# A weight ring of four whole matrices in place of nine half matrices

## The chip, the core and the metric

The kernel runs on one core of one Trainium2 chip. The core has a matmul engine (TensorE, PE in the profile; its weight loads are listed as PEld), a vector engine (DVE), a scalar engine (ACT), a GpSimd engine (POOL) and a sync engine (SyncE, SP), which here issues most DMAs. Sixteen DMA engines move data between the chip's memory and the core's on-chip memory of 128 partitions. The metric is the time of one execution in microseconds (us), less is better.

## The reference

One encoder block on 1024 tokens of 1024 floats: attention in two head groups, and then a feed-forward part in which each token goes to 4 of 32 experts. The change touches the second part alone. In float32:

```python
D_MODEL, SEQ, N_EXPERTS, TOP_K, D_FF = 1024, 1024, 32, 4, 1024

def clamped_swiglu(g, u):
    g = jnp.minimum(g, SWIGLU_LIMIT)
    u = jnp.clip(u, -SWIGLU_LIMIT, SWIGLU_LIMIT)
    return (u + 1.0) * (g * jax.nn.sigmoid(SWIGLU_ALPHA * g))

def moe_ffn(h, router_w, router_b, w_gate, b_gate, w_up, b_up, w_down, b_down):
    logits = jnp.dot(h, router_w) + router_b
    top_logit, top_idx = lax.top_k(logits, TOP_K)
    gate = jax.nn.softmax(top_logit, axis=-1)
    ...
    def expert_block(args):
        xb, e = args
        g = xb @ w_gate[e] + b_gate[e]
        u = xb @ w_up[e] + b_up[e]
        return clamped_swiglu(g, u) @ w_down[e] + b_down[e]
    # each expert's rows are scaled by their gate and added to their tokens' rows
```

Each expert has three matrices of 1024 x 1024 floats (4.19 MB each): gate, up and down. All 32 experts' matrices are read once, 403 MB in all.

## The kernel before

Attention, its output projection and the router take the first 860 us. Then `experts` runs 32 turns, one expert each, the fullest first. A turn handles 128 token rows and, in the first 15 turns, a few more: `WIDTHS` gives 176 down to 130 rows for turns 0 to 14 (wide turns) and 128 for turns 15 to 31 (narrow turns).

What PE does in a turn `at`: `gate_up` computes gate and up in eight steps f of 128 hidden columns, each step 8 matmuls for gate and 8 for up, with the weights as the stationary operand. Then `transpose_x` transposes the next turn's x rows, and `down` runs 16 matmuls (`ya_bank`, line 1693), and in a wide turn a second set for the rows over 128 (`yb_bank`, line 1706). Then the next `gate_up` begins. A matmul in float32 is two passes, which is why 128 matmuls of a turn stand as 256 in a timeline.

VectorE and ScalarE follow each step of gate/up (bias, clamp, sigmoid, product, into `hidden`), VectorE adds the down bias (`bias_rows`) and copies the transposed x (`x_copies`). GpSimd's queue runs in the order add results of turn b to the output by an indirect DMA, wait for it, read the table of turn b + 2 (`fetch`), gather its x rows.

The weights go through `ring`, which has `RING` = 9 slots of 2 MB; a turn takes `CHUNKS` = 6 of them in a fixed rotation (`ring_slot`, line 1216). Pieces 0 to 3 are gate and up, left half of the columns first (gate 0, up 0, gate 1, up 1); pieces 4 and 5 are the upper and the lower half of down's rows. SyncE issues all loads in this order (lines 1361 to 1369), the bias row of down (`load_bias`) behind piece 3, and ahead of each load waits until the slot's last piece was used (`wait_free`, line 1335): a half of gate or up is free after four steps of its turn's gate/up, half a down matrix by `d_half` or when down ends (both halves when `yb` ends in a wide turn). PE waits in `wait_weights` (line 1661) on one semaphore for each slot: twice for two pieces in gate/up (steps 0 and 4), and twice in down.

So the ring holds one turn and a half. A load of a gate or up half writes 2 KB runs (512 floats of a row), one of down 4 KB runs.

Of the kernel before, what the change touches and what calls it, by code (L numbers as in the profile page):

```python
# [24 lines left out]
P = 128  # L25
D = 1024
# [5 lines left out]
DC = D // P  # L32
# [19 lines left out]
LEFT_W = 128  # L52
LEFT = SEQ * TOPK // LEFT_W + E
ROUNDS = -(-SEQ // LEFT_W)
RING = 9
CHUNKS = 6
WMAX = 192
HF = FF // 2
LIMIT, ALPHA = 7.0, 1.702
# [1159 lines left out]
def experts(nc, io, keep):  # L1219
# [6 lines left out]

    with ExitStack() as ctx:
        m = Mem(nc, ctx)
        ring = m.sb("ring", [P, RING, DC, HF])
        bias_cur = m.sb("bias_cur", [P, 2 * FC])  # L1230
        masks = m.sb("masks", [P, 2, TURNS])
        tab = m.sb("tab", [P, 2, 2], U32)
# [69 lines left out]
        g_sig_ready = m.sem("g_sig_ready")  # L1302
        hidden_zero = m.sem("hidden_zero")
        hidden_ready = m.sem("hidden_ready")
        d_half = m.sem("d_half")
        ya_done = m.sem("ya_done")
        yb_done = m.sem("yb_done")
        y_out = m.sem("y_out")
# [6 lines left out]

        def down_part(at, c):

            return ring[:, ring_slot(at, 4 + c)].rearrange("p k n -> p (k n)").rearrange("p (k n) -> p k n", n=D)

        with nc.Block() as block:  # L1320

            @block.sync
            def _(sp):
                def load(at, c, e):
                    s = ring_slot(at, c)
                    if c < 4:
                        half, which = divmod(c, 2)
                        src = io[("w_gate", "w_up")[which]][bass.ds(e, 1), :, half * HF:(half + 1) * HF]
                        dst = ring[:, s]
                    else:  # L1330
                        src = io["w_down"][bass.ds(e, 1), (c - 4) * HF:(c - 3) * HF, :]
                        dst = down_part(at, c - 4)
                    sp.dma_start(dst, src.rearrange("one (k p) n -> p (one k) n", p=P)).then_inc(w_here[s], 16)

                def wait_free(at, c):
                    if c < 4:
                        sp.wait_ge(gu_done, at * FC + 4 * (c // 2 + 1))
                    elif wide(at):
                        sp.wait_ge(yb_done, wides(at) + 1)
                    elif c == 4:  # L1340
                        sp.wait_ge(d_half, at - wides(at) + 1)
                    else:
                        sp.wait_ge(ya_done, at + 1)

                def load_bias(b, at, e):
                    if at >= 2:
                        sp.wait_ge(biased, 2 * at - 2)
                        if wides(at - 1):
                            sp.wait_ge(biased_b, wides(at - 1))
                    sp.dma_start(b_row[:, at % 2, :], io["b_down"][bass.ds(e, 1), :].rearrange("one d -> (one d)")  # L1350
                                 .partition_broadcast(P)).then_inc(b_here[at % 2], 16)
                    if wide(at):
                        n = parts(WIDTHS[at])
                        q, c = P // n, D // n
                        for j in range(n):
                            sp.dma_start(b_more[j * q:(j + 1) * q, at % 2, 0:c],
                                         io["b_down"][bass.ds(e, 1), j * c:(j + 1) * c].rearrange("one d -> (one d)")
                                         .partition_broadcast(q)).then_inc(b_here[at % 2], 16)

                sp.dma_start(masks[:], io["masks"]).then_inc(masks_in, 16)  # L1360
                for at in range(TURNS):
                    e = sp.value_load(keep["owner_i"][0:1, at:at + 1], min_val=0, max_val=E - 1)
                    for c in range(CHUNKS):
                        q = at * CHUNKS + c
                        if q >= RING:
                            wait_free(*divmod(q - RING, CHUNKS))
                        load(at, c, e)
                        if c == 3:
                            load_bias(at, at, e)
                sp.wait_ge(left_ready, 1)  # L1370
                left = sp.value_load(left_n[0:1, 0:1], min_val=0, max_val=LEFT)
                with sp.If(0 < left):
                    with sp.Fori(0, LEFT) as j:
                        b = sp.snap(j)
                        e = sp.value_load(left_owner[0:1, bass.ds(b, 1)], min_val=0, max_val=E - 1)
                        with sp.If(b < left):
                            sp.wait_ge(biased, b * 2 + 2 * TURNS)
                            for c in range(CHUNKS):
                                load(TURNS, c, e)
                            sp.dma_start(b_row[:, 0, :], io["b_down"][bass.ds(e, 1), :].rearrange("one d -> (one d)")  # L1380
                                         .partition_broadcast(P)).then_inc(b_here[0], 16)
                        sp.nop()
                    sp.nop()
# [257 lines left out]
            def _(pe):  # L1641
# [23 lines left out]
                def gate_up(b, at, width, more):  # L1665
                    pe.wait_ge(x_out, b * 2 + 2)
                    if wide(at):
                        pe.wait_ge(xb_out, wides(at) + 1)
                    for f in range(FC):
                        half, c = divmod(f, FC // 2)  # L1670
                        if c == 0:
                            wait_weights(at, 2 * half, more)
                            wait_weights(at, 2 * half + 1, more)
                        if at or f >= 2:
                            pe.wait_ge(gu_read, b * FC + (f - 1))
                        for i in range(2):
                            w = ring[:, ring_slot(at, 2 * half + i)]
                            for k in range(DC):
                                last = nc.tensor.matmul(gu_bank[:, f % 2, i * 256:i * 256 + width],  # L1679
                                                        w[:, k, c * P:(c + 1) * P], xT[:, k, 0:width],  # L1680
                                                        start=(k == 0), stop=(k == DC - 1))
                        last.then_inc(gu_done, 1)

                def down(b, at, more):
                    if at:
                        pe.wait_ge(biased, b * 2)
                    for k in range(FC):
                        if k % 4 == 0:
                            wait_weights(at, 4 + k // 4, more)
                        w = down_part(at, k // 4)  # L1690
                        pe.wait_ge(hidden_ready, b * FC + (k + 1))
                        for h in range(2):
                            last = nc.tensor.matmul(ya_bank[:, h, :], hidden[:, k, 0:P], w[:, k % 4, h * 512:(h + 1) * 512],  # L1693
                                                    start=(k == 0), stop=(k == FC - 1))
                        if k == 3 and not wide(at) and at < TURNS:
                            last.then_inc(d_half, 1)
                    last.then_inc(ya_done, 1)
                    if wide(at):
                        if wides(at):
# [156 lines left out]
```

## Time and profile before

| | us |
|---|---|
| median of the runs | 2403.13 (2403.08 to 2403.88, 3 runs) |
| the profiled execution | 2413.96 |
| its span, first to last instruction | 2412.2 |
| PE's first gate/up matmul | 893.74 |
| PE busy in the span | 2273.2 (94%) |

The profile shows one execution. It took 10.8 us longer than the median; durations are taken from it, and a change found in it is applied to the median. The granted clock is the share of TensorE's full 2.4 GHz that the throttle gave: 1.00, or 0.50 (1.2 GHz). A row of a stretch gives its bounds, its length, the busy time (and count) of PE, PEld, DVE, ACT and POOL, the granted clock, the DMA share and GB/s. A DMA share is the mean busy share of the 16 engines (slightly over 1 where packets overlap). A releaser is what ended a wait, inferred from semaphores.

### The profile page before, as it was taken

How to read it: one execution, taken by the hardware profiler on the slowest of the kernel's cores; microseconds unless marked ns; L12 is line 12 of the kernel's file. 1: busy time of each engine (PE TensorE's matmuls, PEld its weight loads, DVE VectorE, ACT ScalarE, POOL GpSimd, SP SyncE). 2: the span in 40 equal slices, each digit the busy share in tenths (PEclk: the TensorE clock that was granted, in tenths of full speed). 3: DMA queues.
4: the chain of work that ended last, by engine and by line, in shares of the span. 5: the costliest groups of instructions: out<-in, count | busy, mean ns of one | idle time of the engine just before them, and what ended most of it. 6: DMA issues, size and time to landing. Idle time of an engine off the chain costs nothing.

```text
span 2412.2 us, 36916 instructions
## 1 busy us (share of the span) xinstructions
PE 2273.2 (94%) x15252; PEld 1706.2 (71%) x15252; DVE 778.6 (32%) x2243; ACT 459.0 (19%) x1148; POOL 218.0 (9%) x249
## 2 busy tenths in 40 slices
PE   6999399999999849999999999999999999999997
PEld 3554266666666547788877887788788787887875
DVE  3555244444444422222222222222222222222221
ACT  2333144344444300000000000000010000100000
POOL 0000000000000020111111121111000000000000
PEclk9999599999999959999999999999999999999999
DMA  4000500000000059778887899889989989899881
GB/s 153 24 4 1 159 1 10 27 27 27 27 28 19 27 201 359 249 267 272 293 297 269 291 313 315 282 294 321 341 309 337 346 310 338 313 332 345 308 306 18
DMA packets 204777, 492.25 MB, mean 204 GB/s; under 512 B 17312, under 2 KB 21184, under 8 KB 204432
## 3 DMA queue, kind: packets, MB, share of 16 engines
q1 hardware_dynamic: 181888, 449.27, 50.9%
q0 software_dynamic: 16080, 38.27, 6.9%
q10 hardware_dynamic: 6640, 2.31, 0.4%
q8 instruction: 123, 2.02, 0.3%
q14 instruction: 46, 0.38, 0.0%
HBM read 464.59 MB, written 29.82 MB: 205 GB/s over the span
## 4 chain that ended last, share of the span: by engine, by line
PE 62%; DMA 1%; issue 0%; POOL 0%; DVE 0%; ACT 0%; POOLq 0%; ACTq 0%
PE gu_bank L1679 40%; PE ya_bank L1693 18%; PE yb_bank L1706 3%; PE xa_bank L1649 1%; PE xb_bank L1657 0%; DMA x_rows<-ffn_rows,tab 0%; DMA tab_b<-slot_table 0%; DMA masks<-in_masks 0%; POOL out_y L1433 0%; ACT y_rows L1503 0%; POOLq L1413 0%; DVE y_rows L1561 0%; DVE xT L1577 0%; POOL tab_b L1397 0%; ACTq L1515 0%
## 5 line engine op out<-in xcount | busy, mean ns | idle before, releaser
L1679 PEld LDWEIGHTS gu_bank<-xT,ring 128*128 128x128 f32 x8192 | 965.0, 191 | 15.7 <-issue 15.7
L1679 PE MATMUL gu_bank<-xT,ring 128*128 128x128 f32 (+10 forms) x8192 | 968.5, 281 | 1.0 <-DVE xT L1577 1.0
L1693 PE MATMUL ya_bank<-ring,hidden 128*128 128x512 f32 x1024 | 446.2, 594 | 0.0
L1693 PEld LDWEIGHTS ya_bank<-ring,hidden 128*128 128x128 f32 x1024 | 192.0, 190 | 230.0 <-issue 225.5
L1538 DVE TENSOR_SCALAR g_in<-gu_bank,bias_cur 128x128 f32<-128x128 f32 (+10 forms) x256 | 92.1, 360 | 684.5 <-PE gu_bank L1679 684.5
L1497 ACT ACTIVATE sig<-g_in 128x128 f32<-128x128 f32 (+10 forms) x256 | 81.0, 317 | 876.8 <-DVE g_in L1538 876.8
L1561 DVE TENSOR_TENSOR y_rows<-ya_bank,b_row 128x512 f32<-128x512 f32 x64 | 41.2, 686 | 383.2 <-PE ya_bank L1693 383.2
L484 PE MATMUL proj_bank<-w_in_sb,normT 128*128 128x512 f32 (+3 forms) x432 | 150.0, 501 | 13.7 <-DVE w_in_sb L369 12.9
L1040 PE MATMUL score_bank<-mla_kT,mla_qT 96*128 96x512 f32 x256 | 138.2, 667 | 0.0
L1433 POOL DMA_INDIRECT out_y<-y_rows,tab x32 | 51.8, 1620 | 952.8 <-ACT y_rows L1503 952.8
L1503 ACT ACTIVATE y_rows<-y_rows,tab 128x512 f32<-128x512 f32 x64 | 42.7, 714 | 478.2 <-DVE y_rows L1561 478.2
L484 PEld LDWEIGHTS proj_bank<-w_in_sb,normT 128*128 128x128 f32 (+1 forms) x432 | 70.9, 182 | 82.6 <-issue 79.1
L952 DVE TENSOR_REDUCE real_max<-score_bank 128x1 f32<-128x1024 f32 x64 | 78.3, 1224 | 119.4 <-PE score_bank L1040 119.2
L1161 PE MATMUL score_bank<-w_out_sb,mixedT 128*128 128x512 f32 x256 | 112.0, 595 | 1.6 <-issue 1.6
L797 ACT COPY probsT<-act_bank 128x512 f32<-128x512 f32 (+2 forms) x96 | 51.9, 541 | 247.3 <-PE act_bank L1063 201.4
L1161 PEld LDWEIGHTS score_bank<-w_out_sb,mixedT 128*128 128x128 f32 x256 | 48.0, 190 | 60.4 <-issue 60.4
L1541 DVE TENSOR_SCALAR u_in<-gu_bank,bias_cur 128x128 f32<-128x128 f32 (+10 forms) x256 | 89.8, 351 | 0.0
L1063 PEld LDWEIGHTS act_bank<-ident_sb,probs 128*128 128x128 f32 x256 | 33.3, 150 | 72.0 <-ACT probs L810 47.0
L776 POOL DMA_INDIRECT slot_table<-pair,slot_i x32 | 31.4, 981 | 573.8 <-DVE slot_i L917 566.5
L1550 DVE SCALAR_TENSOR_TENSOR hidden<-u_in,g_sig 128x128 f32<-128x128 f32 (+10 forms) x256 | 76.8, 300 | 8.8
L1040 PEld LDWEIGHTS score_bank<-mla_kT,mla_qT 96*128 96x128 f32 x256 | 47.8, 205 | 44.6 <-issue 44.6
L1063 PE MATMUL act_bank<-ident_sb,probs 128*128 128x128 f32 x256 | 42.4, 291 | 34.6 <-ACT probs L810 34.5
(245 smaller groups left out, 1809.5 us busy)
## 6 DMA issues: line engine op xcount, KB each, us to landing
ring<-in_w_gate SPq DMA_DIRECT2D x64, 2048.0 KB, 13.1
ring<-in_w_up SPq DMA_DIRECT2D x64, 2048.0 KB, 11.1
ring<-in_w_down SPq DMA_DIRECT2D x64, 2048.0 KB, 13.5
b_row<-in_b_down SPq DMA_DIRECT2D x32, 512.0 KB, 10.1
w_in_sb<-in_w_in SPq DMA_DIRECT2D x8, 592.0 KB, 8.9
xt<-in_x SPq DMA_DIRECT2D x8, 512.0 KB, 3.9
resid<-in_x SPq DMA_DIRECT2D x8, 512.0 KB, 4.3
out_y<-resid SPq DMA_DIRECT2D x8, 512.0 KB, 2.6
```

Source lines behind the costliest of these rows:

```text
L484: last = nc.tensor.matmul(proj_bank[0:n, part, 0:c1 - c0], normT[:, t % 2, k, 0:n], w_in[:, k, c0:c1], start=(k == 0), stop=(k == DC - 1))
L952: link(v.tensor_reduce(real_max[:, n % 2:n % 2 + 1], score_bank[:, j % 2, :], AX.X, ALU.max))
L1040: last = nc.tensor.matmul(bank[:, half * 512:(half + 1) * 512], mla_qT[:, i, cols(t)], mla_kT[:, i, half * 512:(half + 1) * 512], start=Tr ...
L1063: last = nc.tensor.transpose(bank[:, k * P:(k + 1) * P], probs[:, n % 2, (4 * g + k) * P:(4 * g + k + 1) * P], ident[:])
L1161: last = nc.tensor.matmul(score_bank[:, j % 2, half * 512:(half + 1) * 512], mixedT[:, k, :], w_out[:, k, half * 512:(half + 1) * 512], st ...
L1497: nc.scalar.activation(sig[:, f % 2, 0:width], g_in[:, f % 2, 0:width], ACT.Sigmoid, scale=ALPHA)\
L1538: v.tensor_scalar(g_in[:, f % 2, 0:width], gu_bank[:, f % 2, 0:width], bias_cur[:, f:f + 1], LIMIT, ALU.add, ALU.min).then_inc(g_ready, 1)
L1541: v.tensor_scalar(u_in[:, f % 2, 0:width], gu_bank[:, f % 2, 256:256 + width], bias_cur[:, FC + f:FC + f + 1], 1.0 + LIMIT, ALU.add, ALU.min)\
L1550: v.scalar_tensor_tensor(hidden[:, s, 0:width], u_in[:, s % 2, 0:width], 1.0 - LIMIT, g_sig[:, s % 2, 0:width], ALU.max, ALU.mult).then_in ...
L1679: last = nc.tensor.matmul(gu_bank[:, f % 2, i * 256:i * 256 + width], w[:, k, c * P:(c + 1) * P], xT[:, k, 0:width], start=(k == 0), stop= ...
L1693: last = nc.tensor.matmul(ya_bank[:, h, :], hidden[:, k, 0:P], w[:, k % 4, h * 512:(h + 1) * 512], start=(k == 0), stop=(k == FC - 1))
L1706: last = nc.tensor.matmul(yb_bank[j * q:(j + 1) * q, 0:c], hidden[:, k, P:P + q], w[:, k % 4, j * c:(j + 1) * c], start=(k == 0), stop=(k ...
```

## The change

The ring becomes four slots of 4 MB, and each load brings one whole matrix: a turn takes three slots (gate, up, down), so the ring holds one turn and a third. A load has runs of 4 KB. A slot of gate or up is free when all eight steps of gate/up are done, one of down when down ends (when `yb` ends in a wide turn). PE waits for gate and up at step 0 and for down at its first step. The signal `d_half` goes. The bias row now stands behind up.

```diff
--- before.py
+++ after.py
@@ -52,8 +52,8 @@
 LEFT_W = 128
 LEFT = SEQ * TOPK // LEFT_W + E
 ROUNDS = -(-SEQ // LEFT_W)
-RING = 9
-CHUNKS = 6
+RING = 4
+CHUNKS = 3
 WMAX = 192
 HF = FF // 2
 LIMIT, ALPHA = 7.0, 1.702
@@ -1226,7 +1226,7 @@
 
     with ExitStack() as ctx:
         m = Mem(nc, ctx)
-        ring = m.sb("ring", [P, RING, DC, HF])
+        ring = m.sb("ring", [P, RING, DC, FF])
         bias_cur = m.sb("bias_cur", [P, 2 * FC])
         masks = m.sb("masks", [P, 2, TURNS])
         tab = m.sb("tab", [P, 2, 2], U32)
@@ -1302,7 +1302,6 @@
         g_sig_ready = m.sem("g_sig_ready")
         hidden_zero = m.sem("hidden_zero")
         hidden_ready = m.sem("hidden_ready")
-        d_half = m.sem("d_half")
         ya_done = m.sem("ya_done")
         yb_done = m.sem("yb_done")
         y_out = m.sem("y_out")
@@ -1315,7 +1314,7 @@
 
         def down_part(at, c):
 
-            return ring[:, ring_slot(at, 4 + c)].rearrange("p k n -> p (k n)").rearrange("p (k n) -> p k n", n=D)
+            return ring[:, ring_slot(at, 2), 4 * c:4 * c + 4, :]
 
         with nc.Block() as block:
 
@@ -1323,22 +1322,14 @@
             def _(sp):
                 def load(at, c, e):
                     s = ring_slot(at, c)
-                    if c < 4:
-                        half, which = divmod(c, 2)
-                        src = io[("w_gate", "w_up")[which]][bass.ds(e, 1), :, half * HF:(half + 1) * HF]
-                        dst = ring[:, s]
-                    else:
-                        src = io["w_down"][bass.ds(e, 1), (c - 4) * HF:(c - 3) * HF, :]
-                        dst = down_part(at, c - 4)
-                    sp.dma_start(dst, src.rearrange("one (k p) n -> p (one k) n", p=P)).then_inc(w_here[s], 16)
+                    src = io[("w_gate", "w_up", "w_down")[c]][bass.ds(e, 1), :, :]
+                    sp.dma_start(ring[:, s], src.rearrange("one (k p) n -> p (one k) n", p=P)).then_inc(w_here[s], 16)
 
                 def wait_free(at, c):
-                    if c < 4:
-                        sp.wait_ge(gu_done, at * FC + 4 * (c // 2 + 1))
+                    if c < 2:
+                        sp.wait_ge(gu_done, at * FC + FC)
                     elif wide(at):
                         sp.wait_ge(yb_done, wides(at) + 1)
-                    elif c == 4:
-                        sp.wait_ge(d_half, at - wides(at) + 1)
                     else:
                         sp.wait_ge(ya_done, at + 1)
 
@@ -1365,7 +1356,7 @@
                         if q >= RING:
                             wait_free(*divmod(q - RING, CHUNKS))
                         load(at, c, e)
-                        if c == 3:
+                        if c == 1:
                             load_bias(at, at, e)
                 sp.wait_ge(left_ready, 1)
                 left = sp.value_load(left_n[0:1, 0:1], min_val=0, max_val=LEFT)
@@ -1667,17 +1658,16 @@
                     if wide(at):
                         pe.wait_ge(xb_out, wides(at) + 1)
                     for f in range(FC):
-                        half, c = divmod(f, FC // 2)
-                        if c == 0:
-                            wait_weights(at, 2 * half, more)
-                            wait_weights(at, 2 * half + 1, more)
+                        if f == 0:
+                            wait_weights(at, 0, more)
+                            wait_weights(at, 1, more)
                         if at or f >= 2:
                             pe.wait_ge(gu_read, b * FC + (f - 1))
                         for i in range(2):
-                            w = ring[:, ring_slot(at, 2 * half + i)]
+                            w = ring[:, ring_slot(at, i)]
                             for k in range(DC):
                                 last = nc.tensor.matmul(gu_bank[:, f % 2, i * 256:i * 256 + width],
-                                                        w[:, k, c * P:(c + 1) * P], xT[:, k, 0:width],
+                                                        w[:, k, f * P:(f + 1) * P], xT[:, k, 0:width],
                                                         start=(k == 0), stop=(k == DC - 1))
                         last.then_inc(gu_done, 1)
 
@@ -1685,15 +1675,13 @@
                     if at:
                         pe.wait_ge(biased, b * 2)
                     for k in range(FC):
-                        if k % 4 == 0:
-                            wait_weights(at, 4 + k // 4, more)
+                        if k == 0:
+                            wait_weights(at, 2, more)
                         w = down_part(at, k // 4)
                         pe.wait_ge(hidden_ready, b * FC + (k + 1))
                         for h in range(2):
                             last = nc.tensor.matmul(ya_bank[:, h, :], hidden[:, k, 0:P], w[:, k % 4, h * 512:(h + 1) * 512],
                                                     start=(k == 0), stop=(k == FC - 1))
-                        if k == 3 and not wide(at) and at < TURNS:
-                            last.then_inc(d_half, 1)
                     last.then_inc(ya_done, 1)
                     if wide(at):
                         if wides(at):
```

With four slots, gate of a turn takes the slot of the down matrix two turns back, up that of the last turn's gate, and down that of the last turn's up. SyncE's queue in the last narrow turn, before (halves are told apart by their order; an ISA row with a wait holds the wait of the load behind it):

```order
L1333 ISA [waits gu_done]
L1333 DMA ring<-in_w_gate 128x8x512
L1333 DMA ring<-in_w_up 128x8x512 [waits d_half]
L1333 ISA [waits ya_done]
L1333 DMA ring<-in_w_gate 128x8x512
L1333 DMA ring<-in_w_up 128x8x512 [waits gu_done]
L1350 ISA [waits biased_b,biased_e]
L1350 DMA b_row<-in_b_down 128x1024
L1333 DMA ring<-in_w_down 128x4x1024 [waits gu_done]
L1333 ISA [waits gu_done]
L1333 DMA ring<-in_w_down 128x4x1024
```

and after:

```order
L1326 ISA [waits ya_done]
L1326 DMA ring<-in_w_gate 128x8x1024
L1326 DMA ring<-in_w_up 128x8x1024 [waits gu_done]
L1341 ISA [waits biased_b,biased_e]
L1341 DMA b_row<-in_b_down 128x1024
L1326 DMA ring<-in_w_down 128x8x1024 [waits gu_done]
```

Six loads have become three, up stands behind a wait for the whole gate/up stage of the turn before, and the bias row and down stand behind up.

The same queue at the start of the expert stage, where no slot has to be waited for, before:

```order
L1333 ISA
L1333 DMA ring<-in_w_gate 128x8x512
L1333 DMA ring<-in_w_up 128x8x512
L1333 ISA
L1333 DMA ring<-in_w_gate 128x8x512
L1333 DMA ring<-in_w_up 128x8x512
L1350 ISA
L1350 DMA b_row<-in_b_down 128x1024
```

and after:

```order
L1326 ISA
L1326 DMA ring<-in_w_gate 128x8x1024
L1326 DMA ring<-in_w_up 128x8x1024
L1341 ISA
L1341 DMA b_row<-in_b_down 128x1024
```

Before, PE's first matmuls need the first two loads of 2 MB; after, the first two of 4 MB, which are the bytes of before's first four.

## Rows read from the trace of the kernel before

**Rows 1.** The page: engines' busy time, and the chain that ended last.

```profile
PE 2273.2 (94%) x15252; PEld 1706.2 (71%) x15252; DVE 778.6 (32%) x2243; ACT 459.0 (19%) x1148; POOL 218.0 (9%) x249
...
PE 62%; DMA 1%; issue 0%; POOL 0%; DVE 0%; ACT 0%; POOLq 0%; ACTq 0%
```

**Rows 2.** PE's waits from 893.9 us on: who <- releaser, total, times, longest.

```profile
PE gu_bank L1679 <- DVE xT L1577: 1.0, 1, 1.0
```

**Rows 3.** Stretches of the expert stage: bounds, length, engines' busy time, clock, DMA.

```profile
904.00:911.00 7.00, 7.00 (x49) 7.00 (x48) 1.30 (x4) 0.35 (x1) 0.00 (x0) 1.00 1.01 404
2075.00:2081.00 6.00, 6.00 (x56) 6.00 (x55) 1.19 (x5) 0.31 (x1) 0.00 (x0) 1.00 1.03 410
2088.00:2094.00 6.00, 6.00 (x15) 2.66 (x14) 0.00 (x0) 0.00 (x0) 0.00 (x0) 1.00 1.04 387
893.80:899.70 5.90, 5.90 (x20) 5.90 (x21) 0.17 (x1) 0.00 (x0) 1.81 (x2) 0.50 1.04 400
899.90:935.10 35.20, 35.20 (x239) 35.19 (x238) 8.49 (x26) 2.45 (x7) 0.00 (x0) 1.00 1.04 374
2052.10:2095.30 43.20, 43.20 (x297) 35.54 (x296) 11.36 (x37) 3.81 (x10) 3.25 (x3) 1.00 0.92 329
```

**Rows 4.** Timeline of PE at the start: begin, us, what, count [idle before, releaser].

```profile
889.80 1.97 PE L1649 MATMUL xa_bank<-ident_sb,x_rows 128*128 128x128 f32 x8 [7.02 <-DMA x_rows<-ffn_rows,tab]
...
893.74 41.40 PE L1679 MATMUL gu_bank<-xT,ring 128*128 128x176 f32 x256 [0.96 <-DVE xT L1577]
```

**Rows 5.** Timeline of SyncE: issues of weight loads in several stretches.

```profile
871.41 0.42 SPq L1333 DMA_DIRECT2D ring<-in_w_gate  x1
...
876.66 5.24 SPq L1333 DMA_DIRECT2D ring<-in_w_up  x1
...
994.42 0.39 SPq L1333 DMA_DIRECT2D ring<-in_w_down  x1
...
1208.61 0.39 SPq L1333 DMA_DIRECT2D ring<-in_w_down  x1
...
2081.04 0.37 SPq L1333 DMA_DIRECT2D ring<-in_w_down  x1
```

**Rows 6.** DMA issues alone in short windows: count, KB each, us to landing.

```profile
ring<-in_w_up SPq DMA_DIRECT2D x1, 2048.0 KB, 22.6
...
ring<-in_w_down SPq DMA_DIRECT2D x1, 2048.0 KB, 7.9
...
ring<-in_w_down SPq DMA_DIRECT2D x1, 2048.0 KB, 9.1
...
x_rows<-ffn_rows,tab POOLq DMA_INDIRECT x1, 7.9
...
x_rows<-ffn_rows,tab POOLq DMA_INDIRECT x1, 8.8
```

**Rows 7.** Timeline of PE over a wide and a narrow turn's edge.

```profile
1549.26 1.04 PE L1649 MATMUL xa_bank<-ident_sb,x_rows 128*128 128x128 f32 x8
...
1568.33 13.88 PE L1679 MATMUL gu_bank<-xT,ring 128*128 128x132 f32 x121
...
2052.13 28.75 PE L1679 MATMUL gu_bank<-xT,ring 128*128 128x128 f32 x256
2080.71 1.04 PE L1649 MATMUL xa_bank<-ident_sb,x_rows 128*128 128x128 f32 x8
...
2095.32 14.90 PE L1679 MATMUL gu_bank<-xT,ring 128*128 128x128 f32 x132
```

**Rows 8.** Timeline of GpSimd: gathers of x rows of turns 1, 13 and 25.

```profile
893.57 1.06 POOL L1401 DMA_INDIRECT x_rows<-ffn_rows,tab  x1 [7.29 <-PE xb_bank L1657]
...
1540.27 1.11 POOL L1401 DMA_INDIRECT x_rows<-ffn_rows,tab  x1 [6.55 <-DMA tab_b<-slot_table]
...
2067.68 1.04 POOL L1401 DMA_INDIRECT x_rows<-ffn_rows,tab  x1 [1.66 <-DMA tab<-slot_table]
```

## The prediction

> **What bounds the kernel now.** I first read the busy table and the chain of the page: TensorE (PE) is busy 94% of the span, and the chain that ended last is PE's for 62% of it [rows 1]. Then I asked what PE waited for from its first expert matmul to the end of the span: one wait, 1.0 us, on VectorE's copy of x [rows 2]. So from 893.74 us on PE never stands still, and no weight piece is ever late for it; and the granted clock is 1.00 behind 899.9 us [rows 3]. The DMA engines are the next resource: over one narrow turn PE is busy 43.20 us of 43.20 and they 0.92 [rows 3]. The kernel before is bound by PE, with a weight stream that keeps up. A change to that stream can therefore gain nothing in steady state; it can only cost where it makes PE wait. I looked for such places at the start, where the ring is empty, and at each turn's edge, where the ring is smallest.
>
> **The start.** Before, PE's first gate and up matmuls need two 2 MB pieces. They were long there when x came: the x rows landed, PE transposed at 889.80 and began at 893.74, released by VectorE [rows 4]. After, it needs two whole matrices, 8.39 MB, which are the same bytes that before's first four loads bring, from the same issue time (871.41) and behind nothing. The fourth of those loads was issued at 876.66 and landed 22.6 us later, at 899.26 [rows 5, 6]; x rows and tables that shared the engines are in that figure. After, the packets are 4 KB long (whole rows of 1024 floats) where they were 2 KB. The down matrix has had 4 KB packets all along: windows in which only these run moved 404 and 410 GB/s, a window of 2 KB packets 387 [rows 3]. So 8.39 MB take 20.5 us at 410 in place of 21.7 at 387, and the landing moves from 899.26 to 898.0. PE then begins at about 898.1: **4.3 us later** than 893.74. Bounds: with no neighbours' traffic at all the landing is 7.9 us for the first 2 MB [rows 6] and 15.3 us for the other 6.29 MB at 410, which is 894.6, a cost of 0.9; with no saving by packets (899.3), and the x rows of turn 1 (168 rows of 4 KB, 1.7 us at 404 GB/s, issued at 893.57 [rows 8]) all ahead of the last packets, it is 7.2. I take 4.3, since it differs from a measured landing by one small term. Nothing hides it: x is ready at 893.7, and PE has no other work there.
>
> The clock moves with it. PE ran at the lower level (granted 0.50, 1.2 GHz) from 893.8 to 899.7: 20 matmuls in 5.9 us, where the next 35.2 us at full clock had 239, or 40 in 5.9 [rows 3]. So the slow level cost 3.0 us. After, PE stands idle for 5 us longer and then starts the same unbroken run; I let the rise move along and count nothing. If the rise keeps its place at 899.8, only 1.7 us are slow and 2.1 come back; if it takes twice as long, 3.0 are added.
>
> **The turn's edge.** The new ring holds a turn and a third. A gate matrix takes the slot of the down matrix two turns back; up and down take those of the last turn's gate and up, and both are free only when the last matmul of that turn's gate/up stage is done (call this moment T). So up is loaded between T and the start of the next gate/up. SP's order is up, the bias row, down, next gate; behind the new wait for T stand this turn's bias row and down, and PE waits for up first.
>
> In a narrow turn T is 2052.13 + 28.75 = 2080.88, and the next gate/up begins at 2095.32, after transposes and down: 14.44 us [rows 7]. How soon does up land? Before has a load released at just this moment: half a down matrix, issued at 2081.04, 0.16 after T [rows 5]. Such a half landed 7.9 us after its issue when the queue was empty (the one at 994.42), and the one issued at 1208.61 landed after 9.1 [rows 5, 6]. Up is twice that; the second 2.10 MB in 4 KB packets at 404 GB/s take 5.2 us. So 0.16 + 7.9 + 5.2 = 13.3 us after T, **1.1 us before it is needed: cost zero**. The cover is PE's transposes and down, which already run there. Upper bound: a start of 9.1 and the 387 GB/s of 2 KB packets (5.4) give 14.7, late by 0.22 us at each of the 16 edges behind a narrow turn, 3.5 us in all. Below zero it can't go, as PE waits for nothing there now. In a wide turn the gap is longer, from about 1549.4 (the transposes start at 1549.26) to 1568.33, 18.9 us [rows 7], and 5.6 us are spare.
>
> The others have more room. The bias row (0.52 MB, 1.3 us) and down follow up and land about 13.3 + 1.3 + 10.4 = 25 us after T; down is needed at 14.4 + 28.8, 43 us after T. The next gate waits for the end of this turn's down, which is 14.4 us after T, when the queue still has down to bring; it is needed a whole turn later. All must be over by the next T, or up stands behind it: the engines' share of 0.92 in 43.20 us is 39.7 us of work, less 0.9 saved by longer packets, so 38.8 us, and 4.4 us are left. The x gather keeps its place (2067.68, landed 7.9 later, 5 us ahead of PE's transposes at 2080.71) [rows 6 to 8].
>
> **The rest.** PE loses three waits per turn, and spent no time at any of them [rows 2]. The removed half-way signal of down released only SP. Half as many weight DMAs mean less work for SP, on which nobody waits. All zero.
>
> **Sum.** 4.3 + 0 + 0. The profiled execution (2413.96 us, span 2412.2) should become 2418.3; the median of the runs is 10.8 us below it, and 2403.13 + 4.3 is **2407.4**. Some 0.2% (4.8 us) is the least that a measurement of this kernel can tell from no change, and the forecast lies just inside.
>
> **Rivals.** (1) Up comes late in narrow turns. It decides at 14.28 us from issue to landing, and each microsecond beyond costs 16. Half a microsecond gives 8.0 + 4.3, **2415.4**, slower. For it: the 9.1 row, and that sixteen DMA engines must all finish. Against: 1.1 us of room by the usual row.
> (2) A long stream runs slower than the down windows show. Of the 7.9 us 2.7 are not transfer, so up has 14.44 − 0.16 − 2.7 = 11.6 us, and PE stalls below 362 GB/s; at 350 up takes 12.0 (16 × 0.4 = 6.4) and the start 24.0 in place of 20.5 (3.5): **2417.3**. The rows, 404 and 410 over 6 and 7 us, are far from it [rows 3]. The Trainium skill has a rule that would bring it about: "DMA: Bandwidth & Descriptors", Specifications, gives a core a limit of about 358 GB/s from HBM, and the section "Where 436 GB/s comes from" says that this side binds. By that figure up would take 11.7 us and the time would be an estimated 2412; this trace disagrees by its 410.
> (3) The x gather gets late in wide turns. At 1540.27 it landed in 8.8 us, 0.2 us ahead of PE's transposes at 1549.26 [rows 6 to 8]. If 4 KB weight packets slow it by 1 us in the eight turns of width 140 to 132, 8 + 4.3 give 2415.4. Against: after the change the queue should run empty in the last part of such a stage, just when the gather runs.
> (4) The start is cheaper, the clock's rise keeping its place: 4.3 − 2.1, **2405.3**.
>
> **How the numbers follow.** Forecast 0.72; (1) 0.12; (2) 0.03; (3) 0.04; (4) 0.07; a gain that I see no row for 0.02. The forecast itself spreads over 0.9 to 7.2 at the start and has some two thirds below 4.8 us, so within 0.2% holds 0.49 + 0.07, about 0.56; slower is the rest of it, 0.23, with (1) to (3), 0.42; faster 0.02. The range goes from 2404.5, below rival (4), to 2413, which takes in late starts and the 3.5 us bound of the edge, and leaves out about 2 in 10.
>
> **What would show it.** PE's gate/up beginning near 898.1, released by the DMA of the up matrix, with no other wait on weights; narrow turns still 43.19 us apart; up landing some 13.1 us after its issue; a DMA queue that is empty before each T. A list of PE's waits with the up matrix in it sixteen times would make the forecast wrong, as would a first start before 896 or behind 900.

## The result, and the profile after

| | before | after |
|---|---|---|
| median of the runs, us | 2403.13 (2400.53 to 2403.88, 7 runs) | 2410.86 (2407.25 to 2413.58, 7 runs) |
| ratio, 95% interval | | 1.0032 [1.0019, 1.0044] |
| the profiled execution, us | 2413.96 | 2413.58 |
| its span, us | 2412.2 | 2411.8 |
| masks' load issued (the expert stage's first DMA) | 870.03 | 865.23 |
| first weight load issued | 871.41 | 866.61 |
| PE's first gate/up matmul | 893.74 | 894.50 |
| end of the last gate/up | 2383.23 | 2382.88 |

The changed kernel is slower by 7.7 us of the medians, 4.6 to 10.6 by the interval. That is inside the stated range of 2404.5 to 2413, and on the side "slower by over 0.2%", to which the prediction gave 0.42, less than the 0.56 for a difference within 0.2%.

The two profiled executions last the same, and a reader who stops there would see no cost. The reason is the stage ahead of the experts, which the change doesn't touch: it ended 4.8 us sooner in the profiled execution of after. So both traces have to be read from the first weight load on: 1511.8 us to the end of the last gate/up before (871.41 to 2383.23), 1516.3 after (866.61 to 2382.88). The change costs 4.5 us there in these two executions.

Where they lie: PE's waits from 890 us to the end of the span, in the profile after (who, releaser: total, times, longest), against the one wait of 1.0 us on VectorE in [rows 2]:

```profile
PE gu_bank L1669 <- DMA ring<-in_w_up: 5.3, 1, 5.3
```

The timeline of PE and of SyncE at the start, after; the rows of before are in [rows 4, 5]:

```profile
886.17 1.97 PE L1640 MATMUL xa_bank<-ident_sb,x_rows 128*128 128x128 f32 x8 [8.54 <-DMA x_rows<-ffn_rows,tab]
888.07 1.09 PE L1648 MATMUL xb_bank<-ident_sb,x_rows 48*128 48x48 f32 x8
894.50 40.28 PE L1669 MATMUL gu_bank<-xT,ring 128*128 128x176 f32 x256 [5.35 <-DMA ring<-in_w_up]
```

```profile
865.23 0.34 SPq L1351 DMA_DIRECT2D masks<-in_masks  x1
866.61 0.42 SPq L1326 DMA_DIRECT2D ring<-in_w_gate  x1
867.16 0.65 SPq L1326 DMA_DIRECT2D ring<-in_w_up  x1
```

x is transposed by 889.2, and then PE stands for 5.35 us until the whole up matrix has landed. The chain of waits of after has the same load directly ahead of PE's first gate/up stage (start, length, what):

```profile
867.16 27.21 DMA ring<-in_w_up
894.37 0.14 issue
894.50 40.28 PE gu_bank L1669 x256
```

From there on nothing is late. The last gate/up stage, before and after:

```profile
2354.48 28.75 PE L1679 MATMUL gu_bank<-xT,ring 128*128 128x128 f32 x256
```

```profile
2354.13 28.75 PE L1669 MATMUL gu_bank<-xT,ring 128*128 128x128 f32 x256
```

From the end of the first gate/up stage (935.14 before, 934.79 after) to the end of this one pass 1448.09 us in both. One narrow turn's edge after, PE and then SyncE:

```profile
2051.78 28.75 PE L1669 MATMUL gu_bank<-xT,ring 128*128 128x128 f32 x256
2080.36 1.04 PE L1640 MATMUL xa_bank<-ident_sb,x_rows 128*128 128x128 f32 x8
2081.23 13.90 PE L1683 MATMUL ya_bank<-ring,hidden 128*128 128x512 f32 x32
2094.97 28.75 PE L1669 MATMUL gu_bank<-xT,ring 128*128 128x128 f32 x256
```

```profile
2080.55 0.37 SPq L1326 DMA_DIRECT2D ring<-in_w_up  x1
2081.16 0.39 SPq L1341 DMA_DIRECT2D b_row<-in_b_down  x1
2081.64 0.38 SPq L1326 DMA_DIRECT2D ring<-in_w_down  x1
```

The turn is 43.19 us, as in [rows 7], though up is issued only at its edge. The DMA issues of after from 1691 to 2384 us (count, KB, median us to landing), and three stretches of after (bounds, length, busy time of PE, PEld, DVE, ACT and POOL, clock, DMA share, GB/s):

```profile
ring<-in_w_up SPq DMA_DIRECT2D x16, 4096.0 KB, 13.0
ring<-in_w_down SPq DMA_DIRECT2D x16, 4096.0 KB, 26.9
ring<-in_w_gate SPq DMA_DIRECT2D x15, 4096.0 KB, 24.1
...
x_rows<-ffn_rows,tab POOLq DMA_INDIRECT x15, 6.0
```

```profile
2051.70:2094.90 43.20, 43.20 (x297) 35.54 (x296) 11.37 (x37) 3.81 (x10) 3.34 (x3) 1.00 0.87 326
2076.50:2080.50 4.00, 4.00 (x39) 4.00 (x38) 1.10 (x4) 0.31 (x1) 0.00 (x0) 1.00 0.00 0
...
2083.00:2092.00 9.00, 9.00 (x23) 3.98 (x22) 0.42 (x1) 0.00 (x0) 0.00 (x0) 1.00 1.02 410
```

Up lands 13.0 us after its issue, a little more than a microsecond ahead of need. The second stretch shows the price in DMA time that nobody pays: for the last 4 us of a narrow turn's gate/up the DMA engines move nothing, since no slot is free. Over the whole turn their share is 0.87, where it was 0.92 in [rows 3]. In the third stretch, while up is on its way, they move 410 GB/s.

### The profile page after: what moved, and what is told of

Same layout as the page of the kernel before. It is cut to its first block, busy times and chain, and to the rows that moved or that the text cites. A ratio compares the mean times of both kernels' runs of the same rounds, so it can differ in the third digit from the quotient of the medians.

```text
span 2411.8 us, 36596 instructions
## 1 busy us (share of the span) xinstructions
PE 2267.2 (94%) x15252; PEld 1702.8 (71%) x15252; DVE 779.2 (32%) x2243; ACT 459.2 (19%) x1148; POOL 218.4 (9%) x249
## 4 chain that ended last, share of the span: by engine, by line
PE 62%; DMA 1%; POOL 0%; SPq 0%; issue 0%; ACT 0%; DVE 0%; ACTq 0%; POOLq 0%
PE gu_bank L1669 40%; PE ya_bank L1683 18%; PE yb_bank L1694 3%; DMA ring<-in_w_up 1%; PE xa_bank L1640 1%; PE xb_bank L1648 0%; POOL out_y L1424 0%; ACT y_rows L1494 0%; SPq L1353 0%; DVE y_rows L1552 0%; SPq L1326 0%; ACTq L1506 0%; SPq L1351 0%; POOLq L1456 0%; POOLq L1423 0%
## 6 DMA issues: line engine op xcount, KB each, us to landing
ring<-in_w_up SPq DMA_DIRECT2D x32, 4096.0 KB, 13.1
ring<-in_w_down SPq DMA_DIRECT2D x32, 4096.0 KB, 26.6
```

## The experiments

**Theory A**: the change costs the late start alone, about 5 us, and the rest of the 7.7 is the spread of the untouched stage ahead. **Rival B**: the new ring costs some 3 us more, in executions that were not profiled.

### Both kernels again, the start undone, and the start alone

The kernel before and the changed kernel, as they are:

> The kernel before once more, as a yardstick for the stage ahead of the experts, which no edit touches. Theory A (the change costs the start alone, and the rest of the 7.7 us between the medians is the spread of the untouched stage): 2403 us within 2; from the first weight load's issue to PE's first gate/up 22.3 us (871.41 to 893.74 in the first trace), and from that issue to the end of the last gate/up 1511.8; but the issue itself may stand some microseconds off 871.4. Rival B (the new ring costs some 3 us in executions that were not profiled): the issue stands at 871 again, within 1 us.

> The changed kernel once more. Theory A: first load's issue to PE's first gate/up 27.9 us (866.61 to 894.50 in its first trace), no other wait on weights, and from that issue to the end of the last gate/up 1516.3 (between 1515 and 1519, as the clock's rise falls); the ratio to the kernel before 1.001 to 1.003. Rival B: one or more further waits on the up matrix in the list of PE's waits, and a ratio of 1.003 or more again.

The new ring with turn 0's gate and up in column halves:

```diff
+        early = [m.sem(f"early{i}") for i in range(2)]
...
+                def load_half(c, e, half):
+                    cols = slice(half * HF, (half + 1) * HF)
+                    src = io[("w_gate", "w_up")[c]][bass.ds(e, 1), :, cols]
+                    sp.dma_start(ring[:, c, :, cols], src.rearrange("one (k p) n -> p (one k) n", p=P))\
+                        .then_inc(w_here[c] if half else early[c], 16)
...
-                        load(at, c, e)
+                        if at or c == 2:
+                            load(at, c, e)
+                        else:
+                            load_half(0, e, c)
+                            load_half(1, e, c)
...
-                        if f == 0:
+                        if at == 0 and f == 0:
+                            pe.wait_ge(early[0], 16)
+                            pe.wait_ge(early[1], 16)
+                        if f == (0 if at else FC // 2):
                             wait_weights(at, 0, more)
                             wait_weights(at, 1, more)
```

> The new ring, but in turn 0 gate and up come as column halves in the old order and PE waits for the left halves at step 0 and for the right ones at step 4. This undoes the start alone. Theory A: PE starts 22.3 us after the first load's issue, released by VectorE; the time is the kernel before's, ratio 0.999 to 1.001. Rival B: the 4.5 us of the start come back, 3 us stay: ratio 1.001 to 1.002.

The old ring, in which turn 0 waits for all four pieces:

```diff
                         if c == 0:
                             wait_weights(at, 2 * half, more)
                             wait_weights(at, 2 * half + 1, more)
+                        if at == 0 and f == 0:
+                            wait_weights(at, 2, more)
+                            wait_weights(at, 3, more)
```

> The kernel before with one addition: in turn 0 PE waits for all four pieces of gate and up before its first matmul. This does the start alone, in the old ring. Theory A: PE starts when the fourth piece lands, 27.9 us after the first load's issue (899.26 less 871.41), and the time is 5.5 us over the kernel before, 2 less if the clock's rise keeps its place: 2406 to 2409. Rival B: the same start, and so half of the change's cost at most: 2405 to 2409, with the changed kernel 3 us above it.

Measured on one chip (the kernel before: 2402.66, median of 33 runs; the ratio is an estimate of its own and can differ from that of the medians, which for "changed again" is 1.0029):

| kernel | median, us | ratio, 95% interval |
|---|---|---|
| before again | 2402.73 | 1.0001 [0.9991, 1.0011] |
| changed again | 2409.74 | 1.0025 [1.0015, 1.0035] |
| new ring, first turn in halves | 2404.78 | 1.0004 [0.9993, 1.0014] |
| old ring, first turn waits for four | 2408.12 | 1.0025 [1.0012, 1.0038] |

PE's first gate/up matmul in each: before again, changed again, in halves, and waiting for four.

```profile
890.66 40.41 PE L1679 MATMUL gu_bank<-xT,ring 128*128 128x176 f32 x256 [0.96 <-DVE xT L1577]
```

```profile
899.27 40.66 PE L1669 MATMUL gu_bank<-xT,ring 128*128 128x176 f32 x256 [4.73 <-DMA ring<-in_w_up]
```

```profile
890.60 39.85 PE L1683 MATMUL gu_bank<-xT,ring 128*128 128x176 f32 x256 [0.99 <-DVE xT L1579]
```

```profile
892.73 40.22 PE L1682 MATMUL gu_bank<-xT,ring 128*128 128x176 f32 x256 [7.80 <-DMA ring<-in_w_up]
```

With each kernel's own first weight load (868.66, 872.10, 868.68 and 864.00 in the timelines of SyncE) the start can be compared whatever came before it:

| kernel | first load to first gate/up | first gate/up stage | first load to its end |
|---|---|---|---|
| before | 22.33 | 41.40 | 63.73 |
| before again | 22.00 | 40.41 | 62.41 |
| changed | 27.89 | 40.28 | 68.17 |
| changed again | 27.17 | 40.66 | 67.83 |
| new ring, in halves | 21.92 | 39.85 | 61.77 |
| old ring, waiting for four | 28.73 | 40.22 | 68.95 |

The start alone, put into the old ring, costs what the change costs (1.0025 both; by the table 5.9 us over the mean of the two traces of before, by the ratio 6.0). The start undone in the new ring leaves 1.0004, which can't be told from none, and PE is again released by VectorE. In the trace of the changed kernel's second execution the first wait on up (4.7 us) is again the only one behind 893 us, and in all six traces from the end of the first gate/up stage to the end of the last one passes the same time, 1448.09 us. Theory A holds for the profiled executions, and B has no row. For executions that were not profiled B is not shut out: the interval of the third row reaches 1.0014, which is 3.4 us. The middle column differs by 1.5 us with no regard to the ring: it holds the clock's rise, which fell 2.9 to 6.1 us behind PE's first gate/up matmul.

The spread of the untouched stage is as large as the effect: the masks' load stood at 867.29, 870.72, 867.30 and 862.62 in these four. Its granted clock differs from one execution to the next. The stretch from 400 to 800 us of attention, in the kernel before and in the old ring waiting for four:

```profile
400.00:800.00 400.00, 388.98 (x2794) 255.47 (x2793) 185.31 (x464) 173.14 (x437) 19.67 (x20) 0.96 0.07 25
```

```profile
400.00:800.00 400.00, 387.87 (x2877) 256.41 (x2873) 190.69 (x483) 177.38 (x449) 19.67 (x20) 0.98 0.07 25
```

In equal time, at a clock of 0.96 and of 0.98, PE began 2794 and 2877 matmuls, 3% apart, in code that is the same (the two windows need not hold quite the same part of it). That is why medians of many runs are compared here, and why traces are compared from a common event.

### How near the edge is

The bias row between the edge and up, which makes up land later in every turn:

```diff
                             wait_free(*divmod(q - RING, CHUNKS))
+                        if c == 1:
+                            load_bias(at, at, e)
                         load(at, c, e)
-                        if c == 1:
-                            load_bias(at, at, e)
```

> The new ring with the bias row of down (0.52 MB) loaded between the edge and up, so up lands about 1.3 us later in each turn, and in turn 0 too. In the two traces of the changed kernel up landed 0.57 to 1.64 us ahead of its use in narrow turns, 1.3 on the mean. Theory A (the edge has this little room): the room is used up, PE waits some tenths at about half of the 16 narrow edges or more, 2 to 8 us in all, none in wide turns, and the start is 1.3 to 2 us later: 4 to 10 us over the changed kernel. Rival (the room is larger than the landings say): no wait at an edge, 1.3 to 2 us from the start alone.

Half of down ahead of up, in every turn but the first (`load_down` brings one half of the rows, and PE waits for both halves ahead of down, not shown):

```diff
...
-                        load(at, c, e)
+                        if c == 1 and at:
+                            load_down(at, e, 0)
+                        if c == 2 and at:
+                            load_down(at, e, 1)
+                        else:
+                            load(at, c, e)
                         if c == 1:
...
```

> The new ring with half of the down matrix (2.1 MB) loaded ahead of up in every turn but the first. Up should land 0.2 + 13.1 + 5.2 = 18.5 us after the end of the last gate/up. Theory A (the edge is hidden as long as up lands within 14.45 us in narrow turns and 18.9 in wide ones, and each microsecond beyond costs one): PE waits some 4.0 us at each of 16 narrow edges and nearly nothing at the wide ones, 64 us beside the changed kernel, near 2474. Rival 1: the waits also bring the clock down, and each narrow turn loses some 2 us more: 2500 and over. Rival 2: other work moves into the gap and the cost is far under 64.

With the bias row ahead: 2429.39, ratio 1.0107 [1.009, 1.0124] (the kernel before in this set: 2403.39, median of 23 runs). PE's waits, two rows of its timeline, SyncE at one edge, the issues of up in the narrow turns, and the whole stage's clock:

```profile
PE gu_bank L1669 <- DMA ring<-in_w_up: 23.5, 17, 8.2
```

```profile
2141.82 1.04 PE L1640 MATMUL xa_bank<-ident_sb,x_rows 128*128 128x128 f32 x8
...
2157.60 28.82 PE L1669 MATMUL gu_bank<-xT,ring 128*128 128x128 f32 x256 [1.00 <-DMA ring<-in_w_up]
```

```profile
2142.50 0.35 SPq L1341 DMA_DIRECT2D b_row<-in_b_down  x1
2142.96 1.01 SPq L1326 DMA_DIRECT2D ring<-in_w_up  x1
```

```profile
ring<-in_w_up SPq DMA_DIRECT2D x16, 4096.0 KB, 14.6
```

```profile
906.00:2422.00 1516.00, 1500.32 (x10449) 1212.43 (x10447) 381.07 (x1209) 130.47 (x333) 169.71 (x186) 1.00 0.79 294
```

Of the 17 waits 16 stand at narrow edges, 15.3 us in all, 0.3 to 2.1 each; none stands in a wide turn. So the room was there but small, as theory A has it, but the sizes were too low: 18 to 20 us over the changed kernel, where 4 to 10 were expected. Three terms were too small or left out. Up lands about 2.2 us later, not 1.3: SyncE issues the bias row first, so up is issued 0.6 us behind the edge at 15 of the 16 edges (0.98 at the one shown, where the last gate/up matmul ends at 2141.98) and not 0.03 as in the changed kernel, and it takes 14.6 us to land in place of 13.0. A wait also costs more than its length: from the end of the first gate/up to that of the last it is 1467.25 us, 19.2 over the undisturbed 1448.09, for 15.3 of waiting, so 0.24 more at each edge. Of this 0.07 is the stage, 28.82 us in place of 28.75, and 0.16 is an overlap that is lost: undisturbed, the first gate/up matmul starts 0.16 us ahead of the end of down (2081.23 + 13.90 against 2094.97 in the rows of the result). And the start came 31.1 us after the first load (868.20 to 899.30), 3.6 later than in the changed kernel's two traces, where 1.3 to 2 were expected. The clock stayed at 1.00 from 906 us on.

With half of down ahead: 2514.54, ratio 1.0459 [1.044, 1.0478]. PE's waits, two narrow turns, and three stretches of these:

```profile
PE gu_bank L1681 <- DMA ring<-in_w_up: 72.8, 22, 4.6
```

```profile
2059.99 30.30 PE L1681 MATMUL gu_bank<-xT,ring 128*128 128x128 f32 x256 [4.32 <-DMA ring<-in_w_up]
...
2108.66 31.50 PE L1681 MATMUL gu_bank<-xT,ring 128*128 128x128 f32 x256 [3.77 <-DMA ring<-in_w_up]
```

```profile
2060.00:2063.00 3.00, 3.00 (x14) 3.00 (x15) 0.00 (x0) 0.00 (x0) 0.00 (x0) 0.50 1.05 396
2064.00:2106.00 42.00, 40.89 (x276) 32.88 (x274) 11.08 (x36) 2.83 (x9) 1.62 (x2) 1.00 0.72 273
2107.60:2114.20 6.60, 5.54 (x26) 5.58 (x27) 0.00 (x0) 0.00 (x0) 1.27 (x1) 0.50 1.04 367
```

The lengths of the waits are as computed, about 4.0 us at a narrow edge. But rival 1 of this run is what happened: 105.7 us more than 1448.09, of which 68 are waits, 63 at the 16 narrow edges and 5 at five wide ones. Nearly all of the other 37 comes with the clock: at each of the 16 narrow edges it falls to 0.50 for some microseconds, and the 16 gate/up stages behind them take 30.2 to 31.7 us in place of 28.75, 35 more in all. What is left, some 3 us, is about the lost overlap of 0.16 at each of 21 waits. A narrow edge with a wait of 3.9 us costs 6.3, where one with a wait of about a microsecond costs 1.2.

### The clock at the start, and a better start

Since PE's first microseconds run at the lower level, I kept it busy with matmuls of the identity while it waits for x:

```diff
+                pe.wait_ge(left_ready, 1)
+                for i in range(12):
+                    nc.tensor.matmul(yb_bank[:, 0:P], ident[:], ident[:], start=True, stop=True)
                 transpose_x(0, 0)
                 pe.wait_ge(hidden_zero, 1)
-                pe.wait_ge(left_ready, 1)
```

In the kernel before, and in the new ring with turn 0 in halves:

> The kernel before with 12 matmuls of the identity into an unused bank while PE has nothing to do, behind the planning and ahead of the first transposes of x. Theory A (what the slow clock takes at the start is 2 to 3 us of PE's path): the clock rises while they run or during the transposes, so the transposes and the first gate/up steps run at the full level: the first gate/up stage takes 38.2 to 38.8 us in place of 40.4 to 41.4, the transposes one microsecond less; ratio 0.998 to 0.9990. Rival: PE's gap up to the landing of x keeps the clock low, or the matmuls hold up the transposes: ratio 1.000 to 1.001.

> The new ring with both mends of the start: turn 0 in column halves, and the 12 matmuls that keep PE busy ahead of x. Theory A (the new ring costs nothing but its start): as fast as the old ring with the same matmuls, ratio to the kernel before 0.998 to 0.9990. Rival: some microsecond or two stay with the new ring: ratio 0.9995 to 1.001.

Ratios 0.9986 [0.9972, 1.0] (2401.19) and 0.999 [0.9979, 1.0001] (2402.49), against the same 2403.39. Old ring, then new ring, rows of PE:

```profile
875.93 4.28 PE L1727 MATMUL yb_bank<-ident_sb 128*128 128x128 f32 x24 [1.16 <-DVE left_row L1602]
881.57 1.09 PE L1649 MATMUL xa_bank<-ident_sb,x_rows 128*128 128x128 f32 x8 [1.35 <-DMA x_rows<-ffn_rows,tab]
...
884.23 38.43 PE L1679 MATMUL gu_bank<-xT,ring 128*128 128x176 f32 x256 [0.86 <-DVE xT L1572]
```

```profile
887.31 38.42 PE L1683 MATMUL gu_bank<-xT,ring 128*128 128x176 f32 x256 [0.81 <-issue]
```

The transposes take 1.09 us in place of 1.97 [rows 4], and the first gate/up stage 38.4 in place of 40.4 and 41.4. From the first load's issue (863.53 and 866.52) to the stage's end it is 59.1 us in the old ring and 59.2 in the new: with the start mended the two rings differ by 0.1 us in these two traces. That this is so little is luck, since the same old-ring kernel has 58.2 in a second trace below.

Two more looked for a kernel that beats both. The first holds the first weight load back until the slot tables are there, and has 8 of the matmuls (not shown here) in place of 12; the second is the old ring with the 12 matmuls once more. The edit of the first in SyncE's queue:

```diff
                 sp.dma_start(masks[:], io["masks"]).then_inc(masks_in, 16)
+                sp.wait_ge(tab_in, 16)
+                sp.wait_ge(tab_b_in, 16 * parts(WIDTHS[0]))
```

> The kernel before with the matmuls that keep PE busy (8 of them) and with the first weight load held back until turn 0's slot tables have landed, about 2.5 us in place of 6 us behind the masks' load, as they then share the DMA engines with nothing. Theory A (the start of the old ring hangs on the chain table, x gather, transposes, which the weights slow down): x comes 2 to 4 us sooner after the masks' load (in the first trace PE transposed 19.8 us after it), PE's first gate/up too, the first weights are still there in time; ratio 0.997 to 0.9985. Rival: the weights now come last, or the gather is slowed by them as much as the tables were: no sooner than with the matmuls alone, 0.998 to 1.000.

> The kernel before with the 12 matmuls at the start, once more, beside the run above. Theory A: 59.2 us from the first load's issue to the end of the first gate/up, 3 to 4.5 us less than without them; ratio 0.998 to 0.9990. Rival: the gain was the luck of one set of runs: 0.9995 to 1.0005.

The tables first: 2405.57, ratio 1.001 [0.9999, 1.0021] (the kernel before in this set: 2402.33, median of 23 runs), above what either side expected. PE there:

```profile
881.23 1.97 PE L1651 MATMUL xa_bank<-ident_sb,x_rows 128*128 128x128 f32 x8 [0.94 <-DMA x_rows<-ffn_rows,tab]
...
889.23 41.41 PE L1681 MATMUL gu_bank<-xT,ring 128*128 128x176 f32 x256 [5.02 <-DMA ring<-in_w_up]
```

x came 16.3 us behind the masks' load (864.89), 3.4 sooner than in [rows 4] and as theory A had it, but the first two weight pieces now landed last: the wait changed its owner, as the rival had it. PE stood for 5 us and began 24.3 us behind the masks' load, where before began at 23.7. The 8 matmuls did not bring the clock up either: it was 0.50 from 876 to 895.2 us, so this run mixes two edits, and only the landings tell of the tables' part.

The busy start again: 2402.08, ratio 0.9997 [0.9984, 1.001], in the range of the rival and not of theory A. In the trace the first load's issue to the end of the first stage is 58.2 us, 4 to 5.5 less than without the matmuls; the medians of the two sets are 2.2 and 0.25 us lower, and the second interval holds both none and three. A gain that a trace shows and the medians can't tell from none is left as that; no kernel here is shown to beat the one before.

## Why the prediction held, step by step

**What bounds the kernel: right.** The change gained nothing in steady state, and PE's time from the first gate/up stage's end to the last one's is the same to 0.01 us with either ring.

**The start: right in its mechanism, too small.** PE was to begin 26.7 us after the first load's issue, released by the up matrix. It was, at 27.89 and 27.17, against 22.33 and 22.00 in two executions of before: 5.4 us where 4.3 stood. The term that was too small is the landing, 26.6 us after the issue by the prediction (898.0 less 871.41); the whole up matrix landed at 27.8 and 27.0. The prediction rested on one landing of 2 KB packets, 27.85, and took 1.2 off for longer packets. In the old ring the same bytes landed at 27.8, 28.2 and 28.6 (before, before again, waiting for four), so 27.85 was at the low end, and the means, 28.2 and 27.4, leave 0.8 for the packets. The x rows also took longer: 8.9 and 9.3 us from the gather's issue to its landing in the two traces with 4 KB packets beside it, 7.5 in both traces of the kernel before. That cost nothing here, since PE then waited for up.

**The clock at the start: right.** The rise moved with PE's start: 1.00 began 31.7 us after the first load in both traces of the changed kernel (at 898.3 in the first, 3.8 us behind PE's first gate/up matmul, and 4.5 in the other), where it began 28.4 and 26.1 after it in the two of before. Rival (4), a rise that keeps its place, is out. In the six traces it fell 2.9 to 6.1 us behind PE's start with no regard to the ring, and that shifted the stage by up to 1.5 us; what sets it was not tested.

**The edge: zero, right**, with up landing 13.0 us after its issue where 13.1 was computed. The room was given as 1.1 us; up landed 0.57 to 1.64 us ahead of its use in the two traces, 1.3 on the mean, of which PE needs 0.25 from landing to start (with the bias row ahead, its start follows the landing by 0.25). The least room is so 0.3 us: the mean was forecast well, and the spread left out. The price in rival (1), 16 us for each microsecond, is too low: 19 for 16 waits of 0.96 us on the mean, and 100 for 16 of 3.9, about 25 for each microsecond, since those bring the clock down.

**The other rivals.** (2) At 362 GB/s and below, up would have stalled PE. In the stretch of 9 us in the result it came at 410 GB/s. The limit of about 358 GB/s in the Trainium skill's "DMA: Bandwidth & Descriptors", Specifications, does not show in this trace of one core. (3) The gather of x got faster, not slower. The one that landed 0.2 us ahead of PE's transposes, in 8.8 us [rows 6], took 4.3 after the change and was 3.7 us ahead:

```profile
x_rows<-ffn_rows,tab POOLq DMA_INDIRECT x1, 4.3
```

The stretch around it, before and then after:

```profile
1536.00:1549.00 13.00, 13.00 (x118) 13.00 (x117) 3.56 (x13) 0.94 (x3) 2.06 (x2) 1.00 1.04 384
```

```profile
1536.00:1549.00 13.00, 13.00 (x118) 13.00 (x117) 3.35 (x12) 0.94 (x3) 2.06 (x2) 1.00 0.38 128
```

The DMA engines are now nearly free there, as the prediction argued: their share is 0.38 where it was 1.04.

**The sum.** 4.3 was forecast; the traces give 4.9 (68.0 less 63.1, the means of two each), the runs 7.7 and, in the second set, 6.0 by the ratio (3.6 to 8.4) and 7.1 by the medians. Both intervals hold 4.9, and both medians lie above it. What lies between is within the spread of the untouched stage; that nothing else is in it is not shown. The forecast stood so near the 0.2% line (4.8 us) that a microsecond in one term decided the side, and the other side came true; that the 7.7 still lies in the range is owed to the width that it has for late starts and late edges, of which the start took one microsecond; for the rest no cause is shown.

## What to carry to other kernels

A ring that is counted in whole matrices asks two questions: how many bytes must land before the first matmul, and how late after a stage's last matmul its next input may be issued; the steady state can be free and the start still cost its whole difference. Price a late transfer by its wait, and then ask whether the clock stays: here it did in waits of up to 2.1 us and fell in those of 3.6 and more. Compare traces from an event that the change can't move, here the first weight load, because the untouched stage before it differed by more than the effect.

## What the runs showed of the hardware

- Waits of 0.3 to 2.1 us between dense stretches of matmuls left the granted clock at 1.00 (16 of them, with the bias row ahead); at waits of 3.6 to 4.6 us it fell to 0.50 each time (16 of 16, with half of down ahead), and the gate/up stage behind it took 2.2 us longer on the mean.
- In the attention stage the clock drops to 0.50 for short times though PE was busy 388.98 of 400 us in the kernel before, for 13.7 to 30.7 us between 400 and 800 us by execution. The masks' load was issued at 862.6 in the trace with the least and at 870.0 and 870.7 in those with the most.
- A gather that shares the DMA engines with a weight stream took longer beside 4 KB packets than beside 2 KB ones: the first gather of x landed in 8.9 to 9.6 us in four traces, and in 7.2 to 8.6 in the eight whose first gate and up come in halves. With the engines nearly free it took 4.3.
- At the start the same 8.39 MB, beside the tables and the x rows, landed at nearly the same time with either packet length: 27.8 to 28.6 us after the first issue in 2 KB packets (three traces), 27.0 and 27.8 in 4 KB packets (two).
